# A hybrid decoder block on eight cores: the order of the branch groups and of the gate loads around them

**Profiler page.** The page is one execution under the profiler, slowest core; times in us unless marked ns, Lnnn a source line. Parts: engine busy times, 40 slices in busy tenths (PEclk is TensorE's granted clock), DMA queues, the critical chain, the costliest instruction groups (busy, mean ns, idle before and its releaser), DMA issues.

```text
span 3007.8 us, 39430 instructions; the slowest of 8 cores (2980.7 to 3007.8 us)
## 1 busy us (share of the span) xinstructions
PE 2815.4 (94%) x14282; PEld 1285.9 (43%) x14282; DVE 1771.1 (59%) x2449; ACT 465.6 (15%) x701; POOL 286.3 (10%) x544
## 2 busy tenths in 40 slices
PE   0899999999999999999999999999799996999993
PEld 0344444444444444444444444444344442444441
DVE  7954555545564556554533343346689995766557
ACT  4301111111111110111111111112111110111110
POOL 0000000000000000000000000012111111100000
PEclk9999999999999999999999999999999998999996
DMA  9455556555556465555566565669899999777789
GB/s 259 81 107 111 87 96 102 94 111 97 91 97 123 85 103 95 91 106 96 96 138 130 126 139 128 128 129 190 202 205 217 210 215 227 166 180 176 178 209 317
DMA packets 175306, 431.55 MB, mean 143 GB/s; under 512 B 12432, under 2 KB 85008, under 8 KB 162960
## 3 DMA queue, kind: packets, MB, share of 16 engines
q0 software_dynamic: 77760, 237.01, 48.4%
q1 hardware_dynamic: 97360, 192.02, 19.5%
HBM read 578.54 MB, written 87.43 MB: 221 GB/s over the span
## 4 chain that ended last, share of the span: by engine, by line
PE 83%; DVE 6%; SPq 4%; DMA 4%; issue 2%; ACT 0%; DVEq 0%; ACTq 0%; POOLq 0%
PE ps L359 81%; SPq L1221 1%; DVE PL L1013 1%; DMA BIG<-x 1%; SPq L1213 1%; DVE BIG L644 1%; SPq L1241 1%; DMA PL<-gate_hold 1%; PE ps L438 1%; DMA BIG<-gate_hold 1%; DVE BIG L1106 1%; PE ps L446 1%; SPq L1162 1%; DMA BIG<-ys_hold 1%; PE ps L354 0%
## 5 line engine op out<-in xcount | busy, mean ns | idle before, releaser
L359 PE MATMUL ps<-BIG,WR 128*128 128x512 bf16 x12096 | 2666.6, 380 | 57.5 <-DVE WR L647 32.2
L359 PEld LDWEIGHTS ps<-BIG,WR 128*128 128x128 bf16 x12096 | 1180.6, 98 | 1497.8 <-issue 82.0
L644 DVE TENSOR_TENSOR WR<-WR 128x2048 bf16<-128x2048 bf16 (+1 forms) x390 | 396.1, 1038 | 46.0 <-PE ps L354 46.0
L644 DVE TENSOR_TENSOR BIG<-ps,SV 128x512 f32<-128x512 f32 x296 | 197.3, 687 | 342.0 <-PE ps L359 330.2
L1315 POOL DMA_DIRECT2D WR<-win x324 | 171.6, 532 | 1822.2 <-PE ps L359 1730.9
L647 DVE TENSOR_TENSOR WR<-WR 128x2048 bf16<-128x2048 bf16 (+1 forms) x263 | 272.8, 1038 | 13.1 <-DMA WR<-wo 13.1
L354 PE MATMUL ps<-hh,WR 128*128 128x16 bf16 x1536 | 261.8, 170 | 3.6 <-ACT PL L535 3.6
L602 ACT ACTIVATE SV<-ps 128x512 f32<-128x512 f32 x130 | 77.6, 597 | 1124.0 <-PE ps L359 1026.1
L744 DVE TENSOR_TENSOR SV<-SV,ps 128x512 f32<-128x512 f32 x130 | 89.2, 686 | 271.2 <-ACT SV L626 271.0
L752 DVE TENSOR_TENSOR SV<-SV,ps 128x512 f32<-128x512 f32 x130 | 89.1, 685 | 170.4 <-PE ps L359 170.4
L644 DVE TENSOR_TENSOR SV<-ps,SV 128x512 f32<-128x512 f32 x200 | 133.2, 687 | 89.4 <-PE ps L359 83.2
(11 more groups left out here) (96 smaller groups left out, 829.5 us busy)
## 6 DMA issues: line engine op xcount, KB each, us to landing
WR<-win POOLq DMA_DIRECT2D x300, 512.0 KB, 6.8
WR<-wbr POOLq DMA_DIRECT2D x128, 256.0 KB, 9.2
BIG<-x SPq DMA_DIRECT2D x26, 1024.0 KB, 16.5
WR<-wo POOLq DMA_DIRECT2D x52, 512.0 KB, 8.0
gate_hold<-BIG SPq DMA_DIRECT2D x24, 1024.0 KB, 3.8
BIG<-gate_hold SPq DMA_DIRECT2D x15, 1024.0 KB, 16.3
ys_hold<-STG SPq DMA_DIRECT2D x16, 896.0 KB, 18.4
BIG<-ys_hold SPq DMA_DIRECT2D x14, 1024.0 KB, 24.9
```

What stands on the lines that cost most here:

```text
L359: ins = t.matmul(bank(g, name)[:, 0:TH], w[:, k * 128:(k + 1) * 128], operand(g, m, k), start=fresh and k == 0, stop=k == K - 1, skip_grou ...
L644: return v.tensor_tensor(out=out, in0=in0, in1=in1, op=ALU.add)
```

**Old kernel.**

| what | value |
|---|---|
| time, median of 3 (lowest, highest) | 3008.57 us (3008.2, 3016.83) |
| the profiled execution: time, span | 3009.77 us, 3007.8 us |
| TensorE matmul busy | 2815.4 us, 94% |
| VectorE busy | 1771.1 us, 59% |
| chain that ended last | PE 83%, DVE 6%, SPq 4%, DMA 4%, issue 2% |
| PE busy in tenths, slices 27 to 34 of 40 (each 75.2 us) | 9 7 9 9 9 9 6 9 |
| DMA busy in tenths, the same slices | 9 8 9 9 9 9 9 7 |
| SyncE queue, BIG<-gate_hold, 1024 KB: median us to landing | 16.3 |

**Task.**

```python
h = rmsnorm(x, norm_w)
proj = einsum('bsd,de->bse', h, w_in)
u_p, z_p, u_c, b_c, c_c, z_c, g_logit = split(proj)          # 6 x 2048 columns, then 2 x 4096 gate logits
y_pool = causal_multiscale_pool(u_p, pool_w, pool_scale) * silu(z_p)
y_conv = causal_gated_shortconv(u_c, b_c, c_c, conv_w, conv_b) * silu(z_c)
ys = stack([y_pool, y_conv], axis=2)
br = einsum('bsnc,ncd->bsnd', ys, w_branch)                   # two branches, 2048 -> 4096 each
gates = sigmoid(g_logit.reshape(b, s, 2, d) + gate_b)
merged = sum(gates * br, axis=2)
x = x + einsum('bsd,de->bse', merged, w_out)
return rmsnorm(x, final_norm_w)
```

**Change tried.** The order of the branch groups begins with three groups of branch 0 and then the three of branch 1 for the same chunks; before, it was two and two. The gates that stay are those of (0, 0), (0, 1) and (0, 2), and (1, 0) is the gate made just ahead of them. The places of the later gates are given out from a list: each merge gives its two places to the next two gates, that of the branch 1 group first; before, the places went round by n % 4, and a gate was fetched behind the merge of the group four earlier. The last two gates are fetched after the loads of five of the seven sets of merged tiles; before, they were fetched after all seven. The loads of the other two sets now stand behind them, and so behind the 14th merge.

```diff
--- before.py
+++ after.py
@@ -58,9 +58,18 @@
 GROUPS += [("gt", _n) for _n in range(FIRST + 4, 29)] + [("gl", _n) for _n in (29, 30, 31)] + [("gh", _n) for _n in (29, 30, 31)]
 NA = len(GROUPS)
 
-GATES = [(_n % 2, _n // 2) for _n in range(4, 32)] + [(1, 1), (0, 0), (0, 1), (1, 0)]
-BRANCHES = ([(0, 0), (0, 1), (1, 0), (1, 1)] + [(_n % 2, _n // 2) for _n in range(4, 26)]
+GATES = ([(1, 1), (1, 2)] + [(_n % 2, _n // 2) for _n in range(6, 32)] + [(1, 0), (0, 0), (0, 1), (0, 2)])
+BRANCHES = ([(0, 0), (0, 1), (0, 2), (1, 0), (1, 1), (1, 2)] + [(_n % 2, _n // 2) for _n in range(6, 26)]
             + [(0, 13), (0, 14), (0, 15), (1, 13), (1, 14), (1, 15)])
+
+GATE_PLACE, GATE_BEHIND, GATE_TURN = [0, 1, 2, 3], [None] * 4, [0] * 4
+for _br, _m in BRANCHES:
+    if _br:
+        for _b in (1, 0):
+            if len(GATE_PLACE) < 32:
+                GATE_PLACE.append(GATE_PLACE[BRANCHES.index((_b, _m))])
+                GATE_BEHIND.append(_m)
+                GATE_TURN.append(GATE_PLACE.count(GATE_PLACE[-1]) - 1)
 
 
 SLOT = list(range(16))
@@ -272,20 +281,13 @@
         PIECES = [WR[:, (8 + i) * WSLOT + 1024:(9 + i) * WSLOT].bitcast(F32) for i in range(3)] + [PWf[:, 512:1024]]
         GATE_BUF = [WB, WA, PLf]
 
-        def gate_place(n):
-
-            return 1 if n == 31 else n % 4
-
-        def gate_follows(n):
-            return 29 if n == 31 else n - 4
-
         def gate_quadrant(n, th, ch):
-            if gate_place(n) == 3:
+            if GATE_PLACE[n] == 3:
                 return PIECES[2 * ch + th]
-            return quadrant(GATE_BUF[gate_place(n)], th, ch)
+            return quadrant(GATE_BUF[GATE_PLACE[n]], th, ch)
 
         def gate_loaded(n):
-            return 32 * (n // 4 + 1) if gate_place(n) == 3 else 16 * (n // 4 + (n == 31))
+            return 32 * (GATE_TURN[n] + 1) if GATE_PLACE[n] == 3 else 16 * GATE_TURN[n]
 
         XR = [WB, PLf, WA]
 
@@ -872,7 +874,7 @@
                 if n < 3:
                     v.wait_ge(gate_sig, 2 * (29 + n + 1 - FIRST))
                 else:
-                    v.wait_ge(gate_in[gate_place(n)], gate_loaded(n))
+                    v.wait_ge(gate_in[GATE_PLACE[n]], gate_loaded(n))
                 v.wait_ge(c22_made, g + 1)
                 for th in range(2):
                     for ch in range(2):
@@ -913,7 +915,7 @@
                     for th in range(2):
                         q = quadrant(XR[n], th, ch)
                         add(q, q, dest(g, th, ch)).then_inc(xh_made, 1)
-                v.wait_ge(gate_in[3], 32 * (7 + n + 1))
+                v.wait_ge(gate_in[3], 32 * (GATE_PLACE.count(3) + n + 1))
                 for ch in range(2):
                     for th in range(2):
                         q = quadrant(XR[n], th, ch)
@@ -1198,7 +1200,7 @@
 
             def gates_back(n):
                 br, m = BRANCHES[n]
-                place = gate_place(n)
+                place = GATE_PLACE[n]
                 if place == 3:
                     pieces_in(gate_d[2 * m + br])
                 else:
@@ -1229,7 +1231,7 @@
             def gates_behind(m):
 
                 for n in range(4, 32):
-                    if BRANCHES[gate_follows(n)][1] == m:
+                    if GATE_BEHIND[n] == m:
                         gates_back(n)
 
             for m in range(13):
@@ -1237,11 +1239,13 @@
                 gates_behind(m)
             s.wait_ge(mg_out, 16 * 13)
             for m in range(NT):
+                if m == 5:
+
+                    s.wait_ge(m_tiles, 14)
+                    gates_behind(13)
                 s.wait_ge(pe_prod, at_group("br", BRANCHES.index((0, 15))) + m + 1)
                 s.dma_start(out=TILES[:, 0:6, m], in_=mg_d[m][:, 0:6 * TH].rearrange("q (p c) -> q p c", p=6)).then_inc(
                     lo_in[m], 16)
-            s.wait_ge(m_tiles, 14)
-            gates_behind(13)
             for m in range(NT):
                 s.wait_ge(pe_prod, NT * (NB - 1) + m + 1)
                 s.dma_start(out=TILES[:, 8:15, m],
```

**After the run.** The kernel needs nearly the same time, 0.21% less.

The changed kernel took 3007.35 us (median of 16 executions, from 2999.21) where the kernel before took 3011.77 (median of 16, from 3004.58) in the same jobs. Some executions of both kernels, among them the first that was profiled of the changed one, ran 4 to 17% longer at a lower granted clock on one die or both; without them the medians are 3005.2 us (10 executions) and 3010.9 (12). From these the ratio is 0.9979, 95% interval 0.9969 to 0.9989: about 6 us less, where 17 had been forecast.

The account below looks back on a forecast made before the run. The prediction took TensorE, busy 94% of the span, as the bound, with three waits between gate projections and output projection setting the end. Gains of 6 us at the start and 11 at the last gates summed to 17: 2992 us, range 2981 to 3004.

Parts of the forecast that it names:

- the start of the branch phase: Waits for the upper half of the branch input and for gates: cost 16 us instead of 25, less 3, gain 6.
- the earlier fetch of the last two gates: Wait of 25.71 us for the gate of the group before last, ahead of the output projection: gain 11 us.
- The third branch 0 group: Before branch 1's products: about 12.5 us of TensorE work fills 12.5 of about 18.5 us lost; some 6 stay.
- the late gate of before: Early branch phase: TensorE waits 6.45 us for a gate; after the change this wait moves to the fifth group.
- the strongest way to the other side: DMA saturated: fifth gate takes 23.78 us or longer, next gates and two tiles late, about 3019 us; slower had chance 0.06.
- The three waits of the prediction: TensorE waits for the upper half of the branch input, a late gate, and the gate of the group before last.
- The new wait for the fifth gate: Fifth branch group: gate lands at 2190, TensorE runs dry at 2188.6 and resumes at 2198.7, a wait of 10 us.
- The 18.5 us: Start of branch 1: TensorE time lost between its first and seventh product, waiting for the upper half of the input.
- The further 3 us charged to the next gate: Start of the branch phase: 3 us taken off the gain because the next gate is also fetched later.
- the last gate's load: Gate of the group before last: two tiles fewer ahead are worth 15 us, less about 4, gain 11.
- The rate of 103 GB/s: Queue of the gate and tile loads, 2477.97 to 2541.52: 6.55 MB brought; two tiles fewer ahead are worth 15 us.
- The 4 us for the two delayed tile loads: First output group: two tiles landing behind the gates hold its last products, giving back about 4 us.

**Why the prediction was wrong.**

**The main cause.** Of the 17 us forecast, 6 were to come from the start of the branch phase (the new order and places) and 11 from the earlier fetch of the last two gates. The start brought nothing that can be measured: with the new order and places alone the kernel took 0.9993 of the time before (0.9984 to 1.0003). The third branch 0 group filled 5.3 us where 12.5 had been counted, and the gate of the fifth group took this back: TensorE waits 9.7 us for it, where the late gate of before had cost 2.4. With the last gates moved ahead alone the kernel took 0.9972 (0.9960 to 0.9984), 8 us less, and with both 0.9979 (0.9969 to 0.9989), 6 us less: the gain is that of the last gates, and part of what they won was lost again behind them.

What these steps have in common is that the DMA engines are full, 8 or 9 tenths (9 stands for 90% or more) in every slice of 75 us from the first tile loads to the last gate, in both kernels. The prediction named full DMA engines as the strongest way to the other side, for about 3019 us, but left them out of its sum. In the start, where only the order changed, one wait was exchanged for another; with 1.8 MB of weights left out, the time fell to 0.9935 (0.9914 to 0.9955).

**Right: what would move.** The three waits of the prediction were the ones that changed, and the time fell. The new wait for the fifth gate came and measured 8.7 to 10.6 us on the eight cores against the 10 forecast. That the number fits is in part luck: the first merge, behind which this gate is fetched, and the moment when TensorE runs dry both came about 5.5 us later than forecast (119.0 instead of 113.5 us, and 134.2 instead of 128.8, after the first load of lower tiles; medians of eight cores), and the two errors cancel.

**Wrong: the third branch 0 group fills 12.5 of the 18.5 us lost to the upper tiles, so 6 stay.** The upper tiles are the half of the branch input that branch 1 reads, and the prediction let them land when they had landed before. One more group at work means one more group of weights over the same engines. While the upper tiles were loaded, the weights' queue brought on core 3 (first profile of each kernel; packets, MB landed, share of 16 engines), before, in 55 us:

```profile
q0 software_dynamic: 2134, 3.89, 42.6%
```

and after the change, in 61 us:

```profile
q0 software_dynamic: 2715, 4.95, 48.3%
```

At the rate of the second line the 1.06 MB more are about 6 us of all 16 engines (an estimate). From the first lower load to the first stored merge the kernel went from 111.9 us to 119.0 with a group of 12.5 us added, a gain of 5.3; TensorE's waits for the tiles went from 15.1 to 11.0 (medians of eight cores). With 1.8 MB of weights left out the same stretch took 108.3 us and the waits fell to 3.6. The 18.5 us were also too many for most cores: they were read on the slowest one, whose waits for these tiles sum to 17.9 us where the median core has 15.9.

**Wrong: a late gate costs 6.45 us before.** That was the profile's slowest core. On the other seven cores of the same trace the largest wait of this kind is 0 to 4 us, and in a second profile the largest is 0.4 to 5.1, with a median of 2.4. So the trade was some 2.4 us against 9.7 (medians of eight cores), a loss of 7 and not of 3.5, which takes back the 5.3. The further 3 us charged to the next gate was not seen. Together the start was forecast to gain 6 us; from the first load of lower tiles to the first load of merged tiles it measured 411.6 us before and 413.7 after (medians of eight cores, one profile each).

**Right in size, by a wrong account: the last gate's load is worth 15 us, less 4 for the two tile loads put behind it.** The stretch from the first load of merged tiles to the first output group fell from 68.0 to 58.0 us, and the wait for the last gate in it from 21.4 us to 11.5 (medians of eight cores, one profile each; 15.5 to 31.8 before and 6.1 to 19.3 after). That is close to the 11 forecast, but by luck: both the 15 and the 4 were too high. The rate of 103 GB/s that priced the two tile loads was again the slowest core's; worked out in the same way, the other seven had 108 to 127. Part of the gain is also in the issuing. The gate's load waits for the 14th merge, which comes 31.9 us after the first load of merged tiles. The changed kernel issues it then on all eight cores; the kernel before did so on half of them, and on the others at 34.0 to 42.8 us, since SyncE was still held up issuing the sixth and seventh tile load. How the 10 us divide between fewer bytes ahead and earlier issuing was not measured apart. Nor is the 10 firm: with the last gates moved ahead alone the stretch took 55.8 us, but 67.0 in a profile with the order of the changed kernel and the fifth gate's load left out.

**Missing: what the earlier start of the output projection takes away from the loads behind.** The 4 us for the two delayed tile loads were not seen: TensorE's waits for merged tiles were 0.4 and 0.3 us on a core with the last gates alone moved, and 2.5 us in sum at most in the changed kernel. What gives gain back is a later load in SyncE's queue, the block of x that the third output group adds. On core 3, TensorE's wait had left the engines to the upper merged tiles: weights took 10% of them and seven loads were issued in 25.6 us. With the change weights took 48.5%, the same loads took 61.6 us, and the block of x behind them was issued 21 us later (2578.70 against 2557.38 us) and held TensorE for 18.4 us. From the first output group to the end the median core took 3.5 us longer, core 3 18 and core 5 16. In that execution core 3 is the slowest, and its waits summed to 29.2 us where it had waited 27.45 before. That is one execution, and one in which the changed kernel was the slower. On the other six cores TensorE waited 0 to 3.8 us for x, so the load of x does not account for all of the 3.5 us; and with the last gates alone moved, over 13 executions before and 7 after, the slowest core gained as much as the median core (8 and 7 us).

The Trainium skill, page "DMA: Bandwidth & Descriptors", section on queues, rings and completion order, says that each DMA engine goes round the queues that have work for it, a packet at a time. The traces agree in so far as both queues were served at once: with work in both they took 49.7% and 48.5% of the engines' time, and with the weights' queue nearly idle (10%) the other took 83.8%. The turn-taking by packets they do not show: in the first of these stretches the profile counts 6919 packets of one queue and 2094 of the other.

What stays open: whether the load of x, moved ahead of the upper merged tiles in the queue, would keep the whole 10 us of the end, which was not tried; what else lengthened the time after the first output group on the median core; and whether the DMA engines or the HBM reads behind them set the limit in the start.

**What to carry to other kernels.**

Where the DMA share is near full, a wait of TensorE is also the time in which the other queue catches up: price a filled wait with the bytes that the filling work itself brings in, and follow the same queue past the wait to the next load in program order. Take the size of a wait from all cores, not from the slowest one alone, since its waits are the largest by selection: here all three waits that were priced were largest on it. Two moves in one change deserve two numbers: here one was worth 0.28% and the other nothing that could be measured.

**What the runs showed of the hardware.**

A megabyte that landed through the software queue (float32 in HBM to bf16 in SBUF) took more than twice the engine time of one through SyncE's queue. In 61 us of the changed kernel (core 3, 2514 to 2575 us), 3.80 MB took 48.5% of 16 engines and 8.69 MB took 49.7%: 7.8 against 3.5 us of all 16 engines for one MB. Counted by what was read from HBM, twice what landed, the weights took 3.9 us for one MB, close to SyncE's queue. The MB/s of a slice, which count what lands, therefore say little about how full the engines are: on core 3, from the first load of merged tiles to the first output group, the packet times of all queues added up to 0.98 of 16 engines at 214 GB/s before and to 1.02 at 197 after.

The time to issue depends on the load: the same seven loads took SyncE 25.6 us to issue while the weights' queue took 10% of the engines, and 61.6 us while it took 48.5%.
